# Rotary embedding in the projection: halves of heads swapped by transfers inside SBUF, with a signed sine table

**Profile.** How to read it: one execution, slowest core, us unless ns; L and a number is a source line. 1 busy time by engine, 2 the same in 40 slices (tenths; PEclk the granted TensorE clock), 3 DMA queues, 4 the chain that set the end, 5 groups by cost and what they waited for, 6 DMA issues and landing times. The chain is left out here.

```text
span 3028.3 us, 43868 instructions
## 1 busy us (share of the span) xinstructions
PE 2729.4 (90%) x14369; PEld 2151.9 (71%) x14370; DVE 1630.0 (54%) x3084; ACT 1030.6 (34%) x1888; POOL 426.6 (14%) x367
## 2 busy tenths in 40 slices
PE   6899999996998899999997999489999999999950
PEld 2677778885777779988987888366676667666630
DVE  2622235423897877666575455666544664531507
ACT  4411111112666654444454343022222222222224
POOL 0011111100000000000000000033232333232310
PEclk9899999998999999999998999589999999999985
DMA  6122235535442233222221344277867777864648
GB/s 228 57 91 92 95 132 181 178 128 147 118 110 75 80 83 85 84 75 90 82 67 63 118 139 129 114 262 278 334 238 273 282 293 284 324 208 165 205 178 361
DMA packets 129647, 494.04 MB, mean 163 GB/s; under 512 B 16821, under 2 KB 41477, under 8 KB 115921
## 3 DMA queue, kind: packets, MB, share of 16 engines
q1 hardware_dynamic: 101912, 386.56, 37.6%
q0 software_dynamic: 25680, 98.79, 9.3%
q10 hardware_dynamic: 1896, 6.70, 0.6%
HBM read 391.76 MB, written 100.24 MB: 162 GB/s over the span
## 5 line engine op out<-in xcount | busy, mean ns | idle before, releaser
L437 PE MATMUL prj_acc<-h,prj_w_hi 128*128 128x512 f32 x1600 | 513.2, 402 | 7.8 <-DVE prj_w_lo L663 7.6
L437 PEld LDWEIGHTS prj_acc<-h,prj_w_hi 128*128 128x128 f32 x1600 | 300.3, 189 | 83.1 <-issue 15.9
L1772 PE MATMUL ex_yp<-ex_w_down_raw,ex_hidT 128*128 128x512 f32 x752 | 338.1, 592 | 1.3 <-ACT ex_hidT L1827 1.3
L1867 DVE CAST ex_w_gate_hi<-ex_w_gate_raw 128x2048 fp32r<-128x2048 f32 x64 | 80.8, 1262 | 437.8 <-PE ex_gp L1743 337.3
L437 PE MATMUL prj_acc<-h,prj_w_lo 128*128 128x512 f32 x800 | 313.2, 392 | 0.0
L994 PEld LDWEIGHTS fox_value<-unit_v,fox_probT 128*128 128x128 f32 x2176 | 270.8, 192 | 16.9 <-ACT fox_probT L1024 6.8
L994 PE MATMUL fox_value<-unit_v,fox_probT 128*128 128x64 f32 x2176 | 275.7, 270 | 3.7 <-ACT fox_probT L1024 3.3
L1772 PEld LDWEIGHTS ex_yp<-ex_w_down_raw,ex_hidT 128*128 128x128 f32 x752 | 139.1, 190 | 140.5 <-issue 136.8
L1014 ACT ACTIVATE fox_prob<-fox_prob,fox_low 128x128 f32<-128x128 f32 (+15 forms) x128 | 153.6, 1200 | 114.8 <-DVE fox_low L1059 114.3
L437 PEld LDWEIGHTS prj_acc<-h,prj_w_lo 128*128 128x128 f32 x800 | 150.8, 188 | 32.1
L960 PE MATMUL diff_score<-unit_k_both,unit_q_hi 128*128 128x512 f32 (+2 forms) x320 | 145.0, 453 | 30.9 <-PEq L441 22.2
(11 more groups left out here) (289 smaller groups left out, 5247.6 us busy)
## 6 DMA issues: line engine op xcount, KB each, us to landing
ex_w_gate_raw<-in_w_gate SPq DMA_DIRECT2D x32, 2048.0 KB, 9.8
ex_w_up_raw<-in_w_up SPq DMA_DIRECT2D x32, 2048.0 KB, 11.1
ex_w_down_raw<-in_w_down SPq DMA_DIRECT2D x32, 2048.0 KB, 10.0
w_raw<-in_w_in POOLq DMA_DIRECT2D x24, 512.0 KB, 4.7
unit_q_hi<-q_hi_d SPq DMA_DIRECT2D x32, 384.0 KB, 4.9
unit_q_lo<-q_lo_d SPq DMA_DIRECT2D x32, 384.0 KB, 5.2
mod_xs<-in_w_ada SPq DMA_DIRECT2D x8, 1024.0 KB, 6.5
q_hi_d<-prj_hi SPq DMA_DIRECT2D x32, 256.0 KB, 2.2
```

What stands on the lines that cost most here:

```text
L437: mm = pe.matmul(bank, a_[:, k, :], b_(k, c), start=(k == 0 and a_ is w_hi[w] and b_ is h_hi), stop=(k == KT - 1 and a_ is w_lo[w]))
L1772: mm = pe.matmul(yp[half][:, :], hidT[:, k, :], t.raw["w_down"][:, at], start=(k == 0), stop=(k == FT - 1))
L1867: dve.tensor_copy(w_hi[name][:, at], t.raw[name][:, at]).then_inc(s_hi[name], 1)
```

**Starting point.**

| what | value |
|---|---|
| time, median of 3 runs | 3030.81 us (3027.14 to 3031.15) |
| the profiled execution's own time | 3030.21 us |
| its span in the trace | 3028.3 us |
| TensorE busy with matmuls | 2729.4 us (90% of the span) |
| VectorE busy | 1630.0 us (54%) |
| ScalarE busy | 1030.6 us (34%) |
| GpSimd busy | 426.6 us (14%) |
| mean granted TensorE clock | 0.952 |

**Reference program.**

```python
proj = h @ w_in[l]
dq, dk, dv, fq, fk, fv, f_logit = jnp.split(proj, split_at, axis=-1)

dq = apply_rope(dq.reshape(B, S, 2 * DIFF_HEADS, HEAD_DIM), cos, sin)
dk = apply_rope(dk.reshape(B, S, 2 * DIFF_HEADS, HEAD_DIM), cos, sin)

def apply_rope(x, cos, sin):
    x1, x2 = jnp.split(x, 2, axis=-1)
    ...
    return jnp.concatenate([x1 * c - x2 * s, x2 * c + x1 * s], axis=-1)
```

**Modification.** After `raw` is written, ScalarE's queue issues four transfers inside SBUF of 32 partitions by 512 elements; they put the two halves of each 64-wide head in each other's place in a new pair of buffers, `swapped`. VectorE multiplies `swapped` by the sine table. Once, ahead of the first chunk, it sums each row of the rotation matrix and multiplies the table by the sums and by -1, so that the table has the signs. The rotation products are gone, and with them their semaphore. Two of the four small buffers `z` of the forget gate now lie in `swapped`, so ScalarE waits for their stores before the first chunk.

```diff
         hi = [p.sb(f"hi{i}", [P, BANK], F32R) for i in range(2)]
         lo = [p.sb(f"lo{i}", [P, BANK], F32R) for i in range(2)]
         full = [p.sb(f"full{i}", [P, BANK]) for i in range(2)]
-        z = [p.sb(f"z{i}", [H, BANK]) for i in range(CH)]
+        swapped = [p.sb(f"swapped{i}", [P, BANK]) for i in range(2)]
+        z = [x[0:H, :] for x in swapped] + [p.sb(f"z{i}", [H, BANK])[:, :] for i in range(2, CH)]
+        sign = p.sb("sign", [P, 1])
         ez = [x[0:H, :] for x in (*rsin, *full)]
         ones = p.sb("scan_ones", [H, 1])
         NPIECE, PW = 16, 4 * D // 16
...
         acc = [p.ps(f"acc{i}", [P, BANK]) for i in range(4)]
         tp_ = [p.ps(f"tposed{i}", [P, BANK]) for i in range(2)]
         modp = p.ps("modp", [P, PW])
-        names = ("rope_loaded weights_loaded weights_hi weights_lo projected copied rotated sin_part cos_part roped "
+        names = ("rope_loaded weights_loaded weights_hi weights_lo projected copied sin_part cos_part roped "
                  "chunk_hi chunk_lo v_turned v_copied forget_hi forget_lo forget_biased "
                  "forget_product forget_abs forget_exp forget_ln forget_min forget_diff forget_scan piece_summed piece_steps piece_product piece_copied "
-                 "add_up_made gains_made finals_loaded finals rows_stored").split()
+                 "rope_signed add_up_made gains_made finals_loaded finals rows_stored").split()
         by_pool = ("weights_loaded", "rope_loaded", "finals_loaded")
         s = {n: (t.kept if n in by_pool else p).sem(n) for n in names}
         s_store = [p.sem(f"chunk_stored{i}") for i in range(2)]
         s_vstore = [p.sem(f"v_stored{i}") for i in range(2)]
+        s_swap = [p.sem(f"halves_swapped{i}") for i in range(2)]
+        HALF, SWAPS = HD // 2, 4
         s_fstore = p.sem("neg_f_stored")
         s_piece = [t.kept.sem(f"piece_loaded{i}") for i in range(2)]
         s_mrow = [p.sem(f"mod_row_stored{i}") for i in range(2)]
...
                     hi_lo_products(pe, acc[c][:, :], 2, c).then_inc(s["forget_product"], 1)
 
                 def body(kind, u, U, after):
-                    def rotate(n):
-                        pe.wait_ge(s["copied"], U * NPROJ + n + 1)
-                        if n < 2:
-
-                            pe.wait_ge(s["v_copied"], U * CH)
-                        else:
-                            pe.wait_ge(s["sin_part"], U * NQK + n - 1)
-                        pe.matmul(tp_[n % 2][:, :], t.rot, raw[n % 2][:, :], start=True, stop=True).then_inc(s["rotated"], 1)
-
                     def turn_v(c):
                         pe.wait_ge(s["copied"], U * NPROJ + NQK + c + 1)
                         if c >= 2:
                             pe.wait_ge(s["v_copied"], U * CH + c - 1)
                         else:
 
-                            pe.wait_ge(s["sin_part"], (U + 1) * NQK if kind == "diff" else UNITS * NQK)
                             pe.wait_ge(s["v_copied"], U * CH)
                         for j in range(TPB):
                             mm = pe.transpose(tp_[c % 2][:, j * P:(j + 1) * P], raw[c % 2][:, j * P:(j + 1) * P], t.ident)
...
                         if n >= 4:
                             pe.wait_ge(s["copied"], U * NPROJ + n - 3)
                         hi_lo_products(pe, acc[n % 4][:, :], part, c).then_inc(s["projected"], 1)
-                        if kind == "diff" and 1 <= n <= NQK:
-                            rotate(n - 1)
                         if n > NQK:
                             turn_v(n - NQK - 1)
                         q = piece_at(kind, u, n, late=3)
...
                         wait_weights_free(act, part, U)
                     act.activation(w_hi[part][:, :, :], w_raw[:, :, :], ACT.Copy).then_inc(s["weights_hi"], 1)
 
+                def swap_halves(U, n):
+
+                    act.wait_ge(s["copied"], U * NPROJ + n + 1)
+                    act.wait_ge(s["sin_part"], U * NQK + (n - 1 if n >= 2 else 0))
+                    for q in range(SWAPS):
+                        act.dma_start(swapped[n % 2][q * HALF:(q + 1) * HALF, :], raw[n % 2][(q ^ 1) * HALF:((q ^ 1) + 1) * HALF, :]
+                                      ).then_inc(s_swap[n % 2], 16)
+
                 act.wait_ge(t.s_forget, 32)
                 act.activation(w_hi[2][:, :, :], w_raw[:, :, :], ACT.Copy).then_inc(s["forget_hi"], 1)
                 split_weights(0, 0, free=False)
...
                                 if n < 2:
                                     act.wait_ge(s["v_turned"], U * CH)
                                 else:
-                                    act.wait_ge(s["rotated"], U * NQK + n - 1)
+                                    act.wait_ge(s_swap[n % 2], 16 * SWAPS * (U * CH + n // 2))
                                     act.wait_ge(s["cos_part"], U * NQK + n - 1)
                             elif n < NQK + 2:
                                 done = (U + 1) * NQK if kind == "diff" else UNITS * NQK
-                                act.wait_ge(s["rotated"], done)
+                                act.wait_ge(s_swap[n % 2], 16 * SWAPS * done // 2 if isinstance(done, int) else done * (8 * SWAPS))
                                 act.wait_ge(s["cos_part"], done)
                                 act.wait_ge(s["v_turned"], U * CH)
                             else:
                                 act.wait_ge(s["v_turned"], U * CH + n - NQK - 1)
                             act.activation(raw[n % 2][:, :], acc[n % 4][:, :], ACT.Copy, scale=scale).then_inc(s["copied"], 1)
+                            if n < NQK:
+                                swap_halves(U, n)
                         else:
 
                             act.wait_ge(s_store[n % 2], 32 * (U * CH + n // 2))
...
                         elif n % CH == CH - 1 and after:
                             split_weights(n // CH - 1, U + 1)
 
+                act.wait_ge(s_fstore, 16 * CH)
                 units(act, body)
 
             @block.vector
...
 
                 for c in range(CH):
                     dve.wait_ge(s["forget_product"], c + 1)
-                    dve.tensor_scalar(z[c][:, :], acc[c][0:H, :], t.bforget[:, 0:1], None, ALU.add).then_inc(s["forget_biased"], 1)
+                    dve.tensor_scalar(z[c], acc[c][0:H, :], t.bforget[:, 0:1], None, ALU.add).then_inc(s["forget_biased"], 1)
                     dve.wait_ge(s["forget_biased"], c + 1)
-                    dve.scalar_tensor_tensor(out=ez[c], in0=z[c][:, :], scalar=-1.0, in1=z[c][:, :], op0=ALU.mult, op1=ALU.min
+                    dve.scalar_tensor_tensor(out=ez[c], in0=z[c], scalar=-1.0, in1=z[c], op0=ALU.mult, op1=ALU.min
                                              ).then_inc(s["forget_abs"], 1)
                     dve.wait_ge(s["forget_abs"], c + 1)
-                    dve.tensor_scalar(z[c][:, :], z[c][:, :], 0.0, None, ALU.min).then_inc(s["forget_min"], 1)
+                    dve.tensor_scalar(z[c], z[c], 0.0, None, ALU.min).then_inc(s["forget_min"], 1)
                 for c in range(CH):
                     dve.wait_ge(s["forget_ln"], c + 1)
                     dve.wait_ge(s["forget_min"], c + 1)
-                    dve.tensor_tensor(ez[c], ez[c], z[c][:, :], ALU.subtract).then_inc(s["forget_diff"], 1)
+                    dve.tensor_tensor(ez[c], ez[c], z[c], ALU.subtract).then_inc(s["forget_diff"], 1)
                     dve.wait_ge(s["forget_diff"], c + 1)
                     if c:
                         dve.wait_ge(s["forget_scan"], c)
                     start = z[c - 1][:, BANK - 1:BANK] if c else 0.0
-                    dve.tensor_tensor_scan(z[c][:, :], ones[:, :].to_broadcast([H, BANK]), ez[c], start, ALU.mult, ALU.add
+                    dve.tensor_tensor_scan(z[c], ones[:, :].to_broadcast([H, BANK]), ez[c], start, ALU.mult, ALU.add
                                            ).then_inc(s["forget_scan"], 1)
                 dve.wait_ge(s["forget_scan"], CH)
+                dve.tensor_reduce(sign[:, :], t.rot, X, ALU.add).then_inc(s["rope_signed"], 1)
+                dve.wait_ge(s["rope_signed"], 1)
+                dve.wait_ge(s["rope_loaded"], 32)
+                dve.tensor_scalar(sin[:, :], sin[:, :], sign[:, :], -1.0, ALU.mult, ALU.mult).then_inc(s["rope_signed"], 1)
 
                 st = Steps(dve, s["piece_steps"])
 
...
                         c = n % CH
                         if kind == "diff" and n < NQK:
                             if n == 0:
-                                dve.wait_ge(s["rope_loaded"], 32)
-                            dve.wait_ge(s["rotated"], U * NQK + n + 1)
+                                dve.wait_ge(s["rope_signed"], 2)
+                            dve.wait_ge(s_swap[n % 2], 16 * SWAPS * (U * CH + n // 2 + 1))
 
                             if n >= 2:
                                 dve.wait_ge(s["roped"], U * NQK + n - 1)
                             else:
                                 dve.wait_ge(s["roped"], U * NQK)
```

(4 more changed lines are left out.)

**Predicted.** TensorE was taken to bound the kernel where the change acts, with all added work hidden: 3030.8 - 27.5 = 3003.3 us, with under 1 us for small losses. Predicted 3004 us, range 2998 to 3014; faster by over 0.2% at 0.88.

**Effect.** New time over old: 0.9905, so faster.

| | before | after |
|---|---|---|
| median of 4 runs | 3029.11 us (3027.14 to 3031.15) | 3000.64 us (2999.93 to 3001.46) |
| ratio, 95% interval | | 0.9905 (0.9892 to 0.9918) |
| the profiled execution's own time | 3030.21 us | 3001.46 us |
| its span | 3028.3 us | 2999.6 us |
| TensorE busy, matmuls | 2729.4 us, 14369 | 2700.4 us, 14305 |

The change takes 28.5 us off. TensorE has 64 matmul records fewer (each rotation is two) and is busy for 29.0 us less; the others' busy times hardly move. 3029.1 is the median of before over all four runs.

The account below looks back on a forecast made before the run.

Parts of the forecast that it names:

- small losses: Whole kernel: under 1 us allowed for small losses, on top of 3003.3 us.
- TensorE bounds the kernel there: Diff units: TensorE busy 71.59 of 72 us at clock 1.00, so work leaving it shortens the stage.
- A rotation is worth 0.86 us, 27.5 us in all: TensorE, diff units: 32 rotation products removed, each priced at 6.32 - 5.46 = 0.86 us between ScalarE's copies, 27.5 us in all.
- Four issues take 0.43 us each: ScalarE's queue, each chunk: four added issues at SyncE's 0.43 us make 1.7 us; about 3 us of work in 5.46.
- The halves are there after about 7 us: Swap transfers: 256 KB a chunk land about 7 us after it is ready, before the buffer's next copy at 10.9 us.
- TensorE is stopped only when copies lag by more than three chunks: Diff units: ScalarE's copies may lag TensorE by up to three chunks before it stops; this slack hides one-time work.
- The start is hidden: Before the first chunk: signing the table and waiting for the forget stores, an estimated few us, hidden by the three-chunk slack.
- The way to the slower side: Diff units: issues of 1.15 us, landings after 8 us, 7 us a chunk against 6.32, adding 22 us; slower at 0.06.

**Why the prediction was right, and where it was not.**

The measured outcome has one main cause: 32 rotation products left TensorE, which sets the pace of the differential units, and each had cost it 0.88 us. A unit of eight rotations went from 75.08 to 68.06 us, 7.02 us for eight, and four units make 28.1 us, where 28.5 were measured (3029.1 to 3000.6, ratio 0.9905, 0.9892 to 0.9918). With the products put back beside the transfers the gain was gone (3034.7 us), and with them put back and the first copies not held up the time was that before (3027.2 against 3028.9, ratio 0.9992, interval 0.9982 to 1.0002). The forecast of 3004 us was 3.4 us too high: 1.7 because the median of the kernel before fell from 3030.8 to 3029.1 us with a fourth run, 0.7 for small losses that did not come, and 1.0 because the gain was 28.5 us and not 27.5.

- *TensorE bounds the kernel there.* It held: TensorE was busy 74.67 of 75.08 us in a unit before and 67.65 of 68.06 after.
- *A rotation is worth 0.86 us, 27.5 us in all.* The mechanism was right and the term a little small. It was the difference of a spacing with a rotation (6.32 us) and one without (5.46). The undisturbed spacing is 5.44 us, so the term is 0.88 us and 28.1 us.
- *Four issues take 0.43 us each.* That price was SyncE's. On ScalarE's queue an issue of these transfers took 0.61 us (median of 128), 2.44 us a chunk against the 1.7 forecast. The work stayed under TensorE's 5.44 us, with 0.5 to 1.7 us to spare in most chunks, so the error cost nothing.
- *The halves are there after about 7 us.* They were there sooner: a transfer landed 2.0 us after its issue, and the sine product of the chunk copied at 309.82 us began at 314.32, 4.5 us later. With the transfers left out the copies had the same spacing of 5.44 us, and the projection ended at the same time (last transpose at 683.4 us against 683.5). That kernel was 20 us faster in the end only because its values sent tokens to 46 blocks of experts instead of 47.
- *TensorE is stopped only when copies lag by more than three chunks.* This step failed. It counted the four banks, and forgot that TensorE's queue runs in order and has other readers of the copies in it. The first transpose of v needs the copy of the chunk before the last product, so the lag allowed there is about one chunk. With each transfer cut in two, eight issues and 5.04 us a chunk, ScalarE needed 6.45 us a chunk and fell behind, TensorE waited 24.6 us in all at those transposes and 4.1 for weights split late, lost an estimated 11 us to a lower clock behind these waits, and the kernel took 3037.6 us, 37 more than the changed one. The forecast was right in spite of this step, since ScalarE's load stayed below TensorE's period.
- *The start is hidden.* It held, and for a reason the forecast did not see. The first copy came at 143.6 us instead of 136.8, held up because ScalarE waited for all four stores of the forget gate, two of them out of buffers that it now shares. Without rotations nothing in TensorE's queue needs that copy yet. With the rotations kept, the first of them waited 3.4 us for it, and the granted clock then fell, to 0.50 in a stretch of 2 us, which made about 5 us together. In the changed kernel, copying early again left the projection's length the same (576.8 us from its first product to its last transpose); its time, 2997.9 us, has a ratio to before (0.9893) whose interval overlaps the changed kernel's, so a small gain outside the projection is neither shown nor ruled out.
- *The way to the slower side* was put at 3053 us, for issues of 1.15 us and landings of 8 us. A slower side exists, as the 3037.6 us with eight issues show, but there it was the issue time in ScalarE's queue that did it and not the landing, which stayed at 1.9 us (median).

**What to carry to other kernels.**

Where one engine is busy all of a stage, the price of a small product on it is the difference of two spacings in the timeline. Moving it to transfers gave that price back in full here, where the queue that issues them stayed below the bound engine's period. Count the issues and not the bytes: four of 64 KB were free here, eight of 32 KB cost 37 us. The slack of an engine off the path can be less than the number of buffers says: it ends at the nearest instruction in the bound engine's in-order queue that reads its output. A wait that covers four stores where two would do is worth finding, though here it was hidden. And an experiment that changes values can change the work: in a kernel with routing, look at the instruction counts of the later stages before its time is believed.

**What the runs showed of the hardware.**

An issue of a transfer inside SBUF on ScalarE's queue took 0.61 us (median of 128, 514 to 1772 ns); a store of a high or low part, 128 partitions to HBM, took 0.33 to 0.43 us on SyncE's as a rule. Whether the queue or the kind of transfer makes the difference was not tested. The issue time did not shrink with the size: eight issues of 32 KB took 5.04 us, 0.63 each.

The clock after a wait of TensorE: one of 3.4 us, in a stretch otherwise at 1.00, was followed by 2 us at 0.50 and cost 1.7 us more than it lasted. Five of 4.1 to 7.6 us, in the kernel with eight issues, cost an estimated 2.0 to 2.5 us more each. At the first products of the projection, after an idle time of 7.2 to 7.6 us, the clock was low in every trace, and for how long differed: between 108 and 112 us it was 0.50 in the kernel before and 0.91 in the kernel with the products put back and the first copies not held up, and the projection took 606.2 and 605.0 us.
